# Four constant matrix products taken out of the second layer's gated recurrence

## The chip, the cores and the metric

The kernel runs on one core of a Trainium2 chip. The metric is the device time of one execution in microseconds (us), as the median over several runs. The engines are TensorE (PE in the views, with PEld for its weight loads), VectorE (DVE), ScalarE (ACT), GpSimd (POOL) and SyncE (SP, which here issues DMAs).

## What the reference computes

Two blocks of two layers each run over 512 tokens of width 1024 (the first block also has 256 context tokens). Each layer of the first block projects its normalized input, runs three mixers side by side (a Fourier mixer, attention, and a gated recurrence in both directions), projects their outputs back, and ends in a feed-forward part. The gated recurrence is the one that matters here. It keeps a state of 64 by 64 for each of four heads:

```python
# chunkwise S_t = diag(f_t) S_{t-1} + k_t v_t^T,  o_t = S_t^T q_t
s_new   = exp(last)[..., None] * s + einsum('bhsd,bhse->bhde', kc * exp(last - cum), vc)
o_inter = einsum('bhtd,bhde->bhte', qc * exp(cum), s)
att     = einsum('bhtd,bhsd,bhtsd->bhts', qc, kc, decay)   # decay between t and s
o       = o_inter + einsum('bhts,bhse->bhte', att, vc)
```

The normalization of each layer is scaled and shifted by modulation values, `silu(c) @ w_ada[l] + b_ada[l]`. Parts of that product are computed in the gaps of other stages; the recurrence of the second layer is one of these.

## The kernel before

Everything is written out by hand, one program per engine, with semaphores between them: a producer raises a counter under a name, and a consumer waits for it. TensorE, VectorE, ScalarE and GpSimd each work through their own list in order. SP issues the weight panels into two buffers, each when VectorE has split the panel before it.

The stage of the recurrence (`te_hgrn`, `ve_hgrn`, `gp_hgrn`, `ac_hgrn`, called with l = 0 and l = 1 for the two layers) handles blocks of 128 tokens. Inside a block the attention between tokens is built in levels. There are 14 units, two directions for each of seven block lengths. Unit u (called level u here) does this:

- TensorE (line 2004) multiplies raised keys with raised queries: in the second layer 32 matmuls in the trace, on 64 rows of the array, with 64 columns moved each, into two of the banks 0, 1, 4 and 5.
- VectorE takes the wanted squares out of the result under a mask (line 2282, two copies per level), and raises the queries for the level two units later (line 1928). GpSimd raises the keys for it (line 1936). Level u waits for both from level u - 2.
- VectorE also forms the products of the gates over blocks of doubled length (line 2251).

In the second layer the gaps between levels also hold modulation work. `panel_parts` (line 2085) multiplies a panel's two half pieces with the conditioning vector, into bank 7, on a quarter of the array's columns each, 16 matmuls in the trace; before it may write that bank again, ScalarE must have copied the former result out (line 2155). `panel_sums` (line 2098) adds the four quarters up, by matmuls that move two columns. The number of panels behind each level stands in a list:

```python
HG_STEPS = [[2], [2, 0, 2, 1, 2, 1]]     # layer 0; layer 1: ahead of level 0, behind levels 0 to 4
```

so in the second layer panels 2 and 3 follow level 1, panel 4 level 2, panels 5 and 6 level 3, panel 7 level 4, and their sums come a level later. The half pieces are loaded by SP (line 559) into six buffers, each when the parts that used the buffer before are done. Level 5 is followed by two self products (line 1978), which VectorE uses at line 2289.

Between the sums and the parts stands a call of `dense` (line 2076): one full product of a constant matrix with 512 columns of the queries into bank 7. The next parts open the bank anew, so nobody reads that product. Other calls of `dense` stand ahead of level 0, into bank 3.

Behind the levels come transposes of the keys (line 2018), the states, the outputs (lines 2055 and 2069) and the output projection (line 2388), and VectorE and ScalarE split the third weight panel of that projection (lines 573 and 568) in between.

Of the kernel before, what the change touches and what calls it, by code (L numbers as in the profile page):

```python
# [222 lines left out]
def program(nc, xT, cvec, cols, panels, ada_panels, w_four, lru_gates, mats, rope1, rope2, dft_x, dft_c, masks,  # L223
# [236 lines left out]
    def emit(te, ac, ve, gp, sp):  # L460
# [7 lines left out]
        def wait_bank(b):  # L468
            if b in emptied:
                signal, key = emptied[b]  # L470
                te.wait_ge(*signal[key])
# [71 lines left out]
        def summed_at(l, u):  # L543
            if u < 2:
                return dict(hgrn_steps(l))[-1] if u else []
            return dict(hgrn_steps(l)).get(u - 1, [])
# [1411 lines left out]
        def te_hgrn(l):  # L1958
# [13 lines left out]
            def self_products(fc):  # L1972
                if fc == 0:
                    te.wait_ge(*V[(name, "kq")])
                for a in range(0, N, BANK):
                    to = self_bank(l, fc) + a // BANK
                    wait_bank(to)
                    t = te.matmul(PS[:, to, 0:min(N, a + BANK) - a], BO, b["KQ"][:, fc, a:min(N, a + BANK)],
                                  start=True, stop=True)
                    bank(to, V, name, "self", fc)  # L1980
                T.up(t, (name, "self", fc))

            def level(u, sums=None):
                d, h = level_of(u)
                late, early = sides(d, h)
                if u < 2:
                    te.wait_ge(*V[(name, "QP", d)])
                    te.wait_ge(*keys_ready(l, d))
                else:
                    te.wait_ge(*G[(name, "raised", u - 2)])  # L1990
                    te.wait_ge(*V[(name, "raised", u - 2)])
                for g, (c0, c1) in enumerate(groups):
                    for hh in range(2):
                        wait_bank(level_bank(u, g, hh))
                    if g and sums:
                        sums(steps[-1], level_bank(u, g, 0), BANK // 2)
                    for x in range(2 * (c1 - c0)):
                        j, f = c0 + x // 2, x % 2
                        for hh in range(2):
                            r = slice(hh * HD, (hh + 1) * HD)  # L2000
                            to = level_bank(u, g, hh)
                            queries = b["QP"][d][r, f, j * P:(j + 1) * P].rearrange("p (b t) -> p b t", t=2 * h)
                            keys = early if h == HD else slice(0, P)
                            t = te.matmul(PS[keys, to, x * HD:(x + 1) * HD],  # L2004
                                          U[r, UFF + 2 * d + f, j * P + keys.start:j * P + keys.stop],
                                          queries[:, :, late], start=True, stop=True)
                    T.up(t, (name, "level", u, g))
                    for hh in range(2):
                        bank(level_bank(u, g, hh), A if h == HD else V, name, "pred", u, g, hh)
# [63 lines left out]
            def dense(to, n):  # L2073
                wait_bank(to)
                for _ in range(n):
                    te.matmul(PS[:, to, :], BO, U[:, UQ, 0:SEQ], start=True, stop=True)

            def panel_parts(m, to, at=0):
                if not at:
                    wait_bank(to)  # L2080
                for q in (2 * m, 2 * m + 1):
                    piece = q % len(b["pieces"])
                    te.wait_ge(*piece_landed[piece][(name, q)])
                    for k in range(4):
                        t = te.matmul(PS[k * 32:k * 32 + 32, to, at:at + 2 * P], cv[:, q % 2 * 4 + k, :],
                                      b["pieces"][piece][:, k, :], start=q % 2 == 0, stop=q % 2 == 1,
                                      skip_group_check=True)
                    T.up(t, (name, "half", q))
                bank(to, A, name, "parts", m)

            def panel_sums(ms, to, at):
                if not at:
                    wait_bank(to)
                for i, m in enumerate(ms):
                    te.wait_ge(*A[(name, "parts", m)])
                    for j in range(2):
                        a = at + 4 * i + 2 * j
                        t = te.matmul(PS[:, to, a:a + 2], b["hg_AD"][m % 2][:, j * P:(j + 1) * P], HM[:, 2:4],
                                      start=True, stop=True)
                    T.up(t, (name, "sum", m))  # L2100
                if not at:
                    bank(to, V, name, "mod", ms[-1])
# [9 lines left out]
            for u in range(UNITS):  # L2112
                level(u, panel_sums if l == 0 and u == 1 else None)
                if l and summed_at(l, u):
                    panel_sums(summed_at(l, u), 3, 0)
                if l and 0 < u < 5:
                    dense(7, 1)
                    for m in steps[u]:
                        panel_parts(m, 7)
                if u == 5:  # L2120
                    self_products(0)
                    self_products(1)
# [1599 lines left out]
        def tensor_program():  # L3722
            te_start()
            ended("st", B, T)
            for l in range(DEPTH):
                te_project(l)
                ended(f"wi{l}", B, T)
                te_fourier(l)
                ended(f"fo{l}", B, T)
                te_attention1(l)  # L3730
                ended(f"at{l}", B, T)
                te_hgrn(l)
                ended(f"hg{l}", B, T)
                te_out1(l)
                ended(f"wo{l}", B, T)
                te_ffn1(l)
                ended(f"ff{l}", B, T)
            for l in range(DEPTH):
                te_ffn2(f"a{l}", "b0.y" if l else "fin")
                te_in2(l)  # L3740
                if l == 0:
                    te_moba()
                    ended("mo", B, T)
                te_out2(l)
                te_ffn2(f"b{l}", f"out{l}")
            te_end()
# [262 lines left out]
```

## Time and profile before

| what | value |
|---|---|
| median of three runs | 3627.02 us (3626.42 to 3640.33) |
| the profiled execution's own time | 3632.25 us |
| its span, from first to last instruction | 3630.2 us |
| TensorE busy | 3518.1 us, 97% of the span |
| mean granted clock of TensorE | 0.982 of full speed |
| level 0 of the second layer's recurrence starts | 1275.11 us |
| its output projection starts | 1344.50 us |

The profiled execution is one more execution of the same program. Its span leaves out a little at both ends, so its own time is 2.05 us longer. Granted clock 1.00 is 2.4 GHz and 0.50 is 1.2 GHz.

### The profile page before, as it was taken

Reading aid. Unit: us, or ns where it says so; the run is one execution under the profiler, and the core shown is the slowest. Engines: PE = TensorE matmul, PEld = TensorE weight load, DVE = VectorE, ACT = ScalarE, POOL = GpSimd, SP = SyncE. Lnnn points to the kernel's source line nnn. Section 1 sums busy time; section 2 is a strip of 40 time slices with the busy share of each in tenths; the row PEclk is TensorE's granted clock in tenths of the full one; section 3 lists DMA queues with packets and bytes.
Section 4 is the critical chain, followed back from the end, with each engine's and each line's share of the span. In section 5 each row is a group of like instructions: output and inputs, shape, how many; then the busy total and the mean of one; then the engine's idle time right before and its main releaser. Section 6 shows DMA issues by size and latency. Waiting matters only on the chain.

```text
span 3630.2 us, 57175 instructions
## 1 busy us (share of the span) xinstructions
PE 3518.1 (97%) x23292; PEld 3099.0 (85%) x23292; DVE 2400.0 (66%) x3712; ACT 1513.5 (42%) x2468; POOL 242.0 (7%) x256
## 2 busy tenths in 40 slices
PE   8999999999999899999999999899999999999998
PEld 6866888999978677899889986789998999888997
DVE  6655866565652676577667776677677767567767
ACT  3235353332442634344434444534353434333434
POOL 0020400000001130000010003010001000011000
PEclk9999899999999989999999999999999999999999
DMA  6533012212221122233223322123232223312222
GB/s 261 192 116 121 2 65 84 85 59 87 87 91 59 41 86 93 87 111 106 105 76 111 107 106 86 47 83 98 101 115 87 93 103 113 116 70 86 95 100 93
DMA packets 81986, 346.91 MB, mean 96 GB/s; under 512 B 11024, under 2 KB 13200, under 8 KB 50752
## 3 DMA queue, kind: packets, MB, share of 16 engines
q1 hardware_dynamic: 70416, 305.30, 24.2%
q0 software_dynamic: 9008, 35.87, 2.8%
q8 instruction: 187, 3.06, 0.3%
q10 hardware_dynamic: 2304, 2.10, 0.2%
q14 instruction: 71, 0.58, 0.1%
HBM read 337.46 MB, written 2.10 MB: 94 GB/s over the span
## 4 chain that ended last, share of the span: by engine, by line
PE 78%; DVE 9%; ACT 3%; issue 3%; DMA 1%; POOL 1%; DVEq 0%; ACTq 0%; POOLq 0%
PE PS L2536 26%; PE PS L629 19%; PE PS L596 18%; PE PS L598 3%; PE PS L1377 2%; DVE WL L573 2%; PE PS L2388 2%; ACT WH L568 2%; PE PS L1393 1%; DVE nmax_a L1527 1%; PE PS L1432 1%; PE PS L940 1%; DMA raw<-in_panels 1%; PE PS L2004 1%; PE PS L2390 1%
## 5 line engine op out<-in xcount | busy, mean ns | idle before, releaser
L573 DVE TENSOR_TENSOR WL<-raw,WH 128x2048 fp32r<-128x2048 f32 x176 | 409.2, 2328 | 219.2 <-ACT WH L568 219.0
L568 ACT ACTIVATE WH<-raw 128x2048 fp32r<-128x2048 f32 x176 | 335.1, 1908 | 285.4 <-PE PS L596 155.8
L2701 DVE TENSOR_TENSOR SL<-raw,SH 128x512 fp32r<-128x512 f32 x264 | 180.1, 686 | 53.9 <-ACT SH L2616 44.1
L2536 PE MATMUL PS<-XH_ff,SH 128*128 128x384 f32 (+1 forms) x512 | 159.7, 312 | 0.0
L2536 PE MATMUL PS<-XL_ff,SH 128*128 128x384 f32 (+1 forms) x512 | 159.6, 312 | 0.0
L2536 PE MATMUL PS<-XH_ff,SL 128*128 128x384 f32 (+1 forms) x512 | 159.6, 312 | 0.0
L629 PE MATMUL PS<-XHq,WH 128*128 128x512 f32 (+1 forms) x448 | 157.1, 351 | 2.6 <-DVE XLq L3095 2.6
L629 PE MATMUL PS<-XHq,WL 128*128 128x512 f32 (+1 forms) x448 | 154.0, 344 | 0.0
L629 PE MATMUL PS<-XLq,WH 128*128 128x512 f32 (+1 forms) x448 | 153.9, 344 | 0.0
L2591 ACT ACTIVATE SH<-raw 128x1024 fp32r<-128x1024 f32 x88 | 92.6, 1053 | 113.4 <-PE PS L596 81.1
L2363 DVE SCALAR_TENSOR_TENSOR X<-PS,mod,X 128x512 f32<-128x512 f32 x104 | 63.4, 643 | 106.7 <-PE PS L598 56.7
L2536 PE MATMUL PS<-XH_b,SH 128*128 128x256 f32 x448 | 127.0, 283 | 0.0
L2536 PE MATMUL PS<-XH_a,SH 128*128 128x256 f32 x448 | 127.0, 283 | 0.0
L2536 PE MATMUL PS<-XL_b,SH 128*128 128x256 f32 x448 | 126.8, 283 | 0.0
L2536 PE MATMUL PS<-XL_a,SH 128*128 128x256 f32 x448 | 126.8, 283 | 0.0
L2536 PE MATMUL PS<-XH_b,SL 128*128 128x256 f32 x448 | 126.8, 283 | 0.0
L2536 PE MATMUL PS<-XH_a,SL 128*128 128x256 f32 x448 | 126.8, 283 | 0.0
L629 PE MATMUL PS<-XH_b,WH 128*128 128x256 f32 (+1 forms) x352 | 117.7, 334 | 2.6 <-DVE XL_b L3095 2.6
L596 PE MATMUL PS<-HH_ff,WH 128*128 128x512 f32 x304 | 119.2, 392 | 0.8 <-DVE X L2363 0.8
L629 PE MATMUL PS<-XH_a,WH 128*128 128x256 f32 (+1 forms) x352 | 117.7, 334 | 2.1 <-DVE XL_a L3095 2.1
L596 PE MATMUL PS<-HL_ff,WH 128*128 128x512 f32 x304 | 118.8, 391 | 0.0
L596 PE MATMUL PS<-HH_ff,WL 128*128 128x512 f32 x304 | 118.8, 391 | 0.0
(634 smaller groups left out, 11433.4 us busy)
## 6 DMA issues: line engine op xcount, KB each, us to landing
raw<-in_panels SPq DMA_DIRECT2D x202, 1024.0 KB, 4.8
raw<-in_panels SPq DMA_DIRECT2D x248, 256.0 KB, 3.3
ada_win<-in_ada_panels POOLq DMA_DIRECT2D x18, 1024.0 KB, 5.0
ada_at<-in_ada_panels SPq DMA_DIRECT2D x14, 1024.0 KB, 4.8
piece<-in_ada_panels SPq DMA_DIRECT2D x20, 512.0 KB, 6.3
ada_start<-in_ada_panels POOLq DMA_DIRECT2D x6, 1024.0 KB, 13.2
X<-in_xT SPq DMA_DIRECT2D x4, 768.0 KB, 9.1
FX<-in_dft_x POOLq DMA_DIRECT2D x2, 1024.0 KB, 5.8
```

Of the source, the lines that this page charges most:

```text
L568: H.up(ac.activation(WH[s].rearrange("p k n -> p (k n)"), raw[:, n % 2, :], ACT.Copy), n)
L573: L.up(ve.tensor_tensor(WL[s].rearrange("p k n -> p (k n)"), raw[:, n % 2, :], WH[s].bitcast(F32).rearrange("p k n -> p (k n)"), ALU.subtr ...
L596: t = te.matmul(PS[:, j, :], lhsT, x[:, k, 0:SEQ], start=st, stop=end)
L598: t = te.matmul(PS[:, 2 + j, 0:CTX], lhsT, x[:, k, SEQ:TOK], start=st, stop=end)
L629: t = te.matmul(PS[:, to, cols], w[s][:, k, j * P:(j + 1) * P], x(k)[:, cols], start=k == first and q == 0, stop=k == last and q == 2)
L940: t = te.matmul(PS[:, at + j, :], lhsT, x[:, k, 0:SEQ], start=st, stop=end)
L1377: m = te.matmul(PS[:, 2 * h + a // BANK, 0:min(BANK, nk - a)], Q(c, h, q0), K(c, h, k0 + a, min(BANK, nk - a)), start=True, stop=True)
L2363: t = ve.scalar_tensor_tensor(X[:, m, a:b], PS[:, 2 * q + j, 0:b - a], mod[:, l, m + g_col, q:q + 1], X[:, m, a:b], ALU.mult, ALU.add)
L2388: t = te.matmul(PS[:, to, :], w[s][:, k, cut], b[x][k][:, 0:SEQ], start=st, stop=end)
L2536: mm = te.matmul(PS[:, banks[f](i), 0:half], w[:, op(up, q), k * P:(k + 1) * P], b[x][t][:, k, :], start=first and k == 0 and r == 0, stop ...
L2591: A.up(ac.activation(SH_[:, op(up, 4):op(up, 4) + 2, :].rearrange("p q n -> p (q n)"), quarter(n, 0, 2), ACT.Copy), (up, "A1 high", i))
L2701: return ve.tensor_tensor(SL_[:, op(up, q), :], src, SH_[:, op(up, q), :].bitcast(F32), ALU.subtract)
```

## The change

The call of `dense` behind levels 1 to 4 of the second layer is left out. The parts, the sums, the self products and the calls of `dense` ahead of level 0 stay as they are, and so do the programs of all other engines. No value that reaches the output is touched.

```diff
                 if l and summed_at(l, u):
                     panel_sums(summed_at(l, u), 3, 0)
                 if l and 0 < u < 5:
-                    dense(7, 1)
                     for m in steps[u]:
                         panel_parts(m, 7)
                 if u == 5:
```

## Rows read from the trace of the kernel before

**Rows 1.** The page: busy time by engine, shares of the last chain

```profile
PE 3518.1 (97%) x23292; PEld 3099.0 (85%) x23292; DVE 2400.0 (66%) x3712; ACT 1513.5 (42%) x2468; POOL 242.0 (7%) x256
...
PE 78%; DVE 9%; ACT 3%; issue 3%; DMA 1%; POOL 1%; DVEq 0%; ACTq 0%; POOLq 0%
```

**Rows 2.** Chain that ended last, layer 1's levels: start us, us, engine, tile, line, count

```profile
1278.61 3.68 PE PS L2004 x32
1282.28 1.79 PE PS L2098 x8
1284.08 1.92 PE PS L2076 x2
1285.99 1.91 PE PS L2085 x16
...
1287.92 0.39 ACT AD_hg L2155
...
1288.36 1.16 PE PS L2085 x16
1289.52 1.93 PE PS L2004 x32
1291.45 0.98 PE PS L2098 x8
1292.44 0.96 PE PS L2076 x2
1293.40 1.00 PE PS L2085 x16
...
1296.34 0.54 PE PS L2098 x4
...
1304.29 1.00 PE PS L2085 x16
...
1307.76 1.82 PE PS L1978 x4
...
1311.57 0.04 DVE QP L1928
```

**Rows 3.** Loads of pieces and panels: issues in SP's timeline, and time to landing

```profile
1294.03 0.80 SPq L559 DMA_DIRECT2D piece<-in_ada_panels  x2
1294.88 25.48 SPq L507 DMA_DIRECT2D raw<-in_panels  x2
...
DMA to landing us min/median/max: 3.8/6.3/9.4
```

**Rows 4.** Stretches of the second layer's levels: length, busy by engine, PEclk, DMA share

```profile
1275.00:1278.40 3.40, 2.00 (x32) 1.86 (x32) 3.37 (x6) 3.38 (x7) 0.00 (x0) 0.99 0.77 245
1278.40:1284.00 5.60, 5.39 (x41) 5.28 (x41) 4.82 (x6) 1.55 (x3) 3.63 (x2) 0.50 0.07 26
1284.00:1288.60 4.60, 4.10 (x23) 1.22 (x26) 4.49 (x7) 0.38 (x1) 1.23 (x1) 0.50 0.05 20
...
1297.70:1302.30 4.60, 4.10 (x66) 2.73 (x65) 2.27 (x4) 0.77 (x2) 1.11 (x1) 1.00 0.81 309
...
1309.50:1315.90 6.40, 5.97 (x101) 5.72 (x100) 5.78 (x13) 3.47 (x4) 4.11 (x3) 1.00 0.00 0
1315.90:1323.20 7.30, 6.74 (x64) 6.55 (x62) 7.30 (x8) 0.00 (x0) 4.50 (x3) 0.50 0.31 94
```

**Rows 5.** Timeline of VectorE and GpSimd in layer 1's levels

```profile
1296.38 0.69 DVE L1928 TENSOR_TENSOR QP<-QP,tot 128x512 f32<-128x512 f32 x1 [0.25 <-PE PS L2004]
...
1302.39 0.69 DVE L1928 TENSOR_TENSOR QP<-QP,tot 128x512 f32<-128x512 f32 x1 [2.42 <-PE PS L2004]
...
1302.44 2.13 POOL L1936 TENSOR_TENSOR U<-U,tot 128x768 f32<-128x768 f32 x1 [3.62 <-PE PS L2004]
```

**Rows 6.** The view of stretches, for the first layer's levels

```profile
361.00:367.00 6.00, 5.23 (x84) 5.05 (x84) 4.78 (x4) 5.94 (x9) 0.31 (x1) 1.00 0.01 3
367.00:393.50 26.50, 23.90 (x214) 23.52 (x214) 26.36 (x33) 1.39 (x2) 13.94 (x8) 0.50 0.00 1
```

## Prediction

> **What bounds the kernel.** I read the page first, then the chain that ended last through the second layer's recurrence, then a table of short stretches for that stage, and last the queues of the engines that feed TensorE. The page says that TensorE is busy for 97% of the span and carries 78% of the chain [rows 1]. The change touches about 35 us of 3630, so what counts is which engine sets the pace there. From 1278.61 to 1311.57 the chain is almost nothing but TensorE, piece behind piece: level, sums, dense product, parts, next level [rows 2]. At 1311.57, when level 6 has ended, it passes to VectorE for some levels, so there TensorE is not the bound, but VectorE's work is released by TensorE ending level 6. A shift of level 6 is therefore a shift of all that follows. Behind this stage the panel loads on SP wait for VectorE's splits (the two issues from 1294.88 on lie 25 us apart, [rows 3]), so they move with the compute and hold no gain back.
>
> The clock is the second thing to see. The table gives TensorE 1.00 (2.4 GHz) until about 1278.4, 0.50 (1.2 GHz) from there to 1288.6, 1.00 in the six stretches from there to 1315.9, of which two stand in the rows, and 0.50 again behind that [rows 4]. The same level of 32 matmuls takes 3.68 us at the low clock and 1.93 at the high one, and 16 matmuls of parts 1.91 and 1.00 [rows 2]. So four products that nobody reads have two sides: they cost path time, and they are work that may hold the clock.
>
> **What is removed.** One call of dense is one matmul in the code and two in the trace. Four calls stand behind levels 1 to 4, all on the chain with no gap before or behind: 1.92 us behind level 1, at the low clock, and three at the high clock, 0.96, 0.96 and 0.97 us; the row of 0.96 stands for these three [rows 2]. Together 4.81 us. Bank 7 is written by the dense product and then by the first parts on the same engine, so the wait for the bank moves to the parts and costs nothing new. No DMA, no wait and no other engine's instruction is removed or added.
>
> **What the first one gives.** Without it the parts of panel 2 start at 1284.08 instead of 1285.99. ScalarE must copy them out before panel 3's parts may write the same bank: 0.46 us from the end of the parts at 1287.90 to 1288.36, with 0.39 us of ScalarE in it [rows 2], kept. Panel 3's parts then start at 1286.45. I let the clock rise at the same moment as before, 1288.6, because the engine has been given as much work of nearly the same kind since 1284.1 (1.91 + 1.91 us of parts for 1.92 us of dense and 1.91 us of parts). Panel 3's parts then run wholly at the low clock, 1.91 us instead of 1.16, and level 2 starts at 1288.36 instead of 1289.52, with its first 0.24 us at the low clock, which costs 0.12. Gain: 1.16 - 0.12 = 1.04 us, not 1.92. Bounds: if the rise moves forward with the work, the whole 1.92; if it comes only when the next level and its sums have run at the low clock (1.75 + 0.81 us more than at the high one, from 3.68 against 1.93 and 1.79 against 0.98), 1.04 - 2.56 = -1.5, a loss.
>
> **What the other three give.** If the clock holds, each is plain path: 2.89 us. TensorE then asks for its inputs sooner, and three feeders could be late. GpSimd raises the keys of a level in about 2.1 us, and the result is wanted two levels later; in the row shown it had waited 3.62 us for TensorE, so it has slack [rows 5]. VectorE had 0.25 us of idle before raising the queries of level 3 but 2.42 before level 4's [rows 5]; level 3 ends 1.04 + 0.96 = 2.0 us earlier and VectorE's work ahead of it, released by the end of level 2, only 1.04, so it would lag by 2.0 - 1.04 - 0.25 = 0.7 us. Only level 5, two units on, asks for that result, and the lag is gone behind level 4. The pieces of panels 5 to 7 are loaded when the parts ahead of them are done, so their issue moves with the change: the last two are issued at 1294.03 and just behind, and used from 1304.29 [rows 2, 3]. A piece lands 3.8 to 9.4 us after its issue [rows 3]. With all issues about 2 us and the last uses about 4 us earlier, the use of panel 7's pieces comes near 1304.3 - 3.9 = 1300.4 and their latest landing, by the 9.4, near 1294.0 - 2.0 + 9.4 = 1301.4. I cost this at nothing, by the median of 6.3, with 1.0 us as the upper bound.
>
> **Does the clock hold?** For it: behind the self products TensorE ran levels alone from 1309.5 to 1315.9, 5.97 us busy of 6.40, and the clock stood at 1.00 until the end of that stretch [rows 4]. In the changed kernel no stretch without parts or self products is longer than a level and its sums, 1.93 + 0.98 = 2.9 us, in levels 2 to 5. The stretch 1297.7 to 1302.3 is two parts and a level, no dense product, and stood at 1.00. Against it: the clock fell at 1278.4 behind a stretch of 3.4 us with 2.00 us of level in it and the rest idle, and in layer 0, where no parts stand between the levels, it fell 6 us into the levels and stayed at 0.50 for 26.5 us [rows 4, 6]. So levels alone do not hold the clock for good; with parts between them they probably do, which no row shows over several units.
>
> The Trainium skill ("TensorE: Matmul & The Clock Gate", Part 1 on the clock gate) puts it that the low rate is the default and activity releases it. That rule speaks against taking work away here, and it is the mechanism of rivals 2 and 3 below; the rise at 1288.6, behind 4.1 us of work in a stretch of 4.6, agrees with it. By it alone the sum would be that of rival 3, by the rows it is the one that follows.
>
> **Sum.** -1.04 - 2.89 = -3.93 us. The profiled execution took 3632.25 with a span of 3630.2, so it becomes 3628.3 with a span of 3626.3. It lies 5.2 us above the median of the three runs shown, 3627.02, and I subtract from that: 3623.1 us. Alone this case spans -4.8 (all four at their rows) to -1.5 (rise somewhat later, pieces 1.0 us late): 3622 to 3625.5.
>
> **Rivals.**
> Rival 1, the gain is hidden. VectorE or the pieces take the place of the products, and level 6 ends when it did: 3627. For it: VectorE's slack at level 3 is only 0.25 us. Against it: 2.42 us of idle at level 4 and GpSimd's 3.62 [rows 5].
>
> Rival 2, one more dip. The clock falls once more in levels 2 to 5 and comes back with the two parts behind level 3 or with the self products. The dip in this stage from 1278.4 to 1288.6 held 5.39 + 4.10 = 9.5 us of busy TensorE at half speed [rows 4]; a second one like it costs half of that, 4.7 us. 3623.1 + 4.7 = 3627.8.
>
> Rival 3, on the other side: the clock does not rise at all at 1288.6 and stays low until the self products, as in layer 0 [rows 6]. Then panel 3's parts cost 0.75 more, four levels 1.75 each (7.0), the sums 0.81 twice and 0.54 twice (2.7), the parts of panels 4 to 7 0.91 each (3.6), the self products up to 1.8 more (1.82 at the high clock) [rows 2]. That is 15.9 us, less the 4.81 removed: 11.1 us slower, 3638. It decides from the point at which the low stretch holds more than about 8 us of TensorE's work in excess of before, since each costs half of itself. For it: layer 0. Against it: parts stand between all these levels, and the clock rose here behind parts and one dense product.
>
> That the change does not do what it says can be left out: the four rows are there and nothing reads them.
>
> **Chances.** My forecast 0.62, rival 1 0.10, rival 2 0.18, rival 3 0.08, anything else 0.02. The likeliest case gives 3623.1. For 8 in 10 I reach from below the full 4.81 us, with some scatter of the runs (the three differ by 0.6 us, one lies 13 us up), over rivals 1 and 2 to a few us above them, and leave rival 3 out: 3619 to 3634. Half a per cent, 18 us, is about what a measurement of this kernel tells from no change; no case reaches it on either side, so faster and slower keep only what scatter may give: 0.02 and 0.03, and 0.95 between.
>
> **What would show it.** The profile of the changed kernel should have level 2 starting near 1288.4, no PE piece between sums and parts, level 6 ending about 3.9 us earlier (near 1307.6), VectorE's chain behind it unchanged in length, and the clock at 1.00 from about 1288.6 to about 1312 or 1316. The step on the first product is wrong if the rise moves by more than a microsecond; the step on the other three if the levels 2 to 5 show 3.7 us instead of 1.9, or if idle time of TensorE appears before parts (late pieces) or before level 5 (late queries). The forecast is wrong as a whole if the clock is low anywhere between 1289 and 1308, or if a later stage falls into another clock pattern merely because everything comes 4 us sooner.

## The result: 0.22% slower, and the profile after

Over 20 executions each, the changed kernel took 3639.31 us (median; 3622.57 to 3652.74) and the kernel before 3629.43 (3625.66 to 3640.33). The ratio is 1.0022, with a 95% interval from 1.0013 to 1.0031. I had forecast 3623.1 and a range that ended at 3634.

The two profiled executions themselves lie close together, 3631.4 us of span against 3630.2, so the stage has to be read by itself. In the changed one it starts 4.75 us earlier, by differences ahead of any changed instruction (level 0 starts at 1270.36 against 1275.11), and the output projection starts at 1344.25 against 1344.50: the stage takes 4.5 us more. All of it, and a little over, comes before the end of level 6: from the start of level 0 to there it is 41.5 us against 36.5, and behind it the stage is 0.5 us shorter. These 4.5 us are not the whole of the 9.9 us between the medians: the profiled execution, at 3633.45, is the third fastest of the 20, and where the slower ones lost the rest no profile shows.

The page of the changed kernel, busy time by engine and the shares of the last chain, answers to [rows 1] and shows nothing of this:

```profile
PE 3517.2 (97%) x23284; PEld 3099.1 (85%) x23284; DVE 2401.9 (66%) x3712; ACT 1512.8 (42%) x2468; POOL 243.4 (7%) x256
...
PE 79%; DVE 9%; ACT 3%; issue 3%; POOL 1%; DMA 0%; DVEq 0%; ACTq 0%; POOLq 0%
```

Eight matmuls are gone, and TensorE is busy for 0.9 us less in all, not 4.8: the rest of its work took longer. The chain that ended last in the same stage answers to [rows 2] (start us, us, engine, tile, line, count):

```profile
1273.86 3.68 PE PS L2004 x32
1277.54 1.79 PE PS L2098 x8
1279.34 1.91 PE PS L2085 x16
...
1281.27 0.39 ACT AD_hg L2154
...
1281.71 1.65 PE PS L2085 x16
1283.36 1.93 PE PS L2004 x32
1285.29 0.98 PE PS L2098 x8
1286.27 1.78 PE PS L2085 x16
1288.05 3.61 PE PS L2004 x32
1291.66 0.94 PE PS L2098 x4
1292.60 1.91 PE PS L2085 x16
...
1294.97 1.84 PE PS L2085 x16
1296.82 1.93 PE PS L2004 x32
1298.75 0.98 PE PS L2098 x8
1299.73 1.59 PE PS L2085 x16
1301.32 3.61 PE PS L2004 x32
1304.93 0.94 PE PS L2098 x4
1305.87 3.62 PE PS L1978 x4
1309.49 2.34 PE PS L2004 x32
...
1311.85 0.04 DVE QP L1928
```

Levels 3 and 5 take 3.61 us and levels 2 and 4 take 1.93; the self products take 3.62 us where they took 1.82. Up to the end of level 6 nothing is waited for that was not waited for before. The table of stretches (length, busy time of PE, PEld, DVE, ACT and POOL, granted clock, DMA share, GB/s) says why, and answers to [rows 4]:

```profile
1272.70:1282.90 10.20, 8.53 (x68) 6.45 (x72) 9.29 (x12) 2.87 (x5) 4.88 (x2) 0.50 0.24 76
1282.90:1286.40 3.50, 3.50 (x52) 2.99 (x48) 2.46 (x6) 0.38 (x1) 1.02 (x1) 0.99 0.71 204
1286.40:1296.60 10.20, 9.69 (x84) 6.03 (x76) 7.23 (x11) 0.77 (x2) 3.71 (x2) 0.50 0.82 303
1296.60:1300.00 3.40, 3.40 (x52) 3.09 (x52) 0.92 (x4) 0.38 (x1) 1.16 (x1) 1.00 0.04 12
1300.00:1310.20 10.20, 10.20 (x64) 6.55 (x56) 4.99 (x10) 1.05 (x3) 3.11 (x2) 0.50 0.01 2
```

The clock rises to 2.4 GHz behind level 1 as before, but falls to 1.2 GHz again twice before level 6, although TensorE is busy for 3.50 of 3.50 and 3.40 of 3.40 us ahead of these falls. In the kernel before it stayed at 1.00 from 1288.6 to 1315.9.

One profile is one execution. The other executions carry a mean granted clock each, and it goes with the time: in the 20 executions of the changed kernel the correlation is -0.93, and 0.001 of mean clock is worth 2.9 us. The slowest (3652.74) had 0.975 and the fastest (3622.57, close to the time that I had forecast) 0.984.

### The profile page after: what moved, and what is told of

Its sections match the earlier page's. It is cut to its first block, busy times and chain, and to the rows that moved or that the text cites. A ratio compares the mean times of both kernels' runs of the same rounds, so it can differ in the third digit from the quotient of the medians.

```text
span 3631.4 us, 57159 instructions
## 1 busy us (share of the span) xinstructions
PE 3517.2 (97%) x23284; PEld 3099.1 (85%) x23284; DVE 2401.9 (66%) x3712; ACT 1512.8 (42%) x2468; POOL 243.4 (7%) x256
## 4 chain that ended last, share of the span: by engine, by line
PE 79%; DVE 9%; ACT 3%; issue 3%; POOL 1%; DMA 0%; DVEq 0%; ACTq 0%; POOLq 0%
PE PS L2535 27%; PE PS L629 19%; PE PS L596 19%; PE PS L598 3%; PE PS L1377 2%; PE PS L2387 2%; DVE WL L573 2%; ACT WH L568 1%; PE PS L1393 1%; DVE nmax_a L1527 1%; PE PS L1432 1%; PE PS L2004 1%; PE PS L940 1%; PE PS L2389 1%; PE PS L1717 0%
```

## The experiments

Three theories, of which one was mended on the way. Theory 1: the four products kept the clock up, and without them it falls within the levels. Theory 2: they only spaced the pieces out. Theory 3: the time moved elsewhere. All kernels below were timed against the kernel before, and the table gives the ratio with its interval. Clock is the mean over the timed executions of the mean granted clock; kernels of one group ran on one chip, with the kernel before at 0.9823 in the first and second group and 0.9830 in the third. The last two columns are of the one profiled execution: the time from the start of level 0 to the end of the state outputs (69.5 us in the kernel before, 74.0 in the changed one), and how much of the time from level 0 to the end of the self products was at 0.50 (10.2 and 29.9 us).

| group, kernel | median us, before | ratio | clock | stage | at 0.50 |
|---|---|---|---|---|---|
| 1 changed, again | 3638.78, 3632.81 | 1.0018 [1.0007, 1.0028] | 0.9795 | 73.9 | 30.1 |
| 1 quarter-wide products | 3631.32, 3632.81 | 0.9997 [0.9988, 1.0005] | 0.9822 | 68.7 | 10.2 |
| 1 products behind 2 and 4 | 3636.59, 3632.81 | 1.0011 [0.9999, 1.0024] | 0.9804 | 67.1 | 10.2 |
| 1 products behind 1 and 3 | 3632.92, 3632.81 | 1.0001 [0.9992, 1.0010] | 0.9825 | 67.3 | 10.2 |
| 2 pauses in their place | 3644.55, 3629.79 | 1.0041 [1.0029, 1.0053] | 0.9770 | 84.1 | 38.8 |
| 2 each product twice | 3632.79, 3629.79 | 1.0005 [0.9997, 1.0014] | 0.9832 | 71.5 | 6.8 |
| 2 filled waits | 3625.61, 3629.79 | 0.9987 [0.9978, 0.9996] | 0.9841 | 66.4 | 3.4 |
| 2 filled waits and late products | 3624.33, 3629.79 | 0.9985 [0.9977, 0.9994] | 0.9849 | 63.9 | 3.4 |
| 3 products behind 2, 3 and 4 | 3632.16, 3628.54 | 1.0006 [0.9997, 1.0015] | 0.9815 | 76.5 | 27.3 |
| 3 product behind 1 alone | 3628.48, 3628.54 | 0.9996 [0.9988, 1.0005] | 0.9826 | 67.4 | 10.2 |
| 3 filled waits, none of the four | 3627.05, 3628.54 | 0.9999 [0.9987, 1.0010] | 0.9816 | 71.3 | 23.3 |
| 3 filled waits, behind 1 and 3 | 3624.80, 3628.54 | 0.9986 [0.9978, 0.9995] | 0.9841 | 64.1 | 3.4 |

**The changed kernel once more**, with no edit.

> The changed kernel once more, for a second profile and for a time beside the runs below. Theory 1 (the four products kept TensorE's clock at 2.4 GHz, and without them it falls to 1.2 GHz again within levels 2 to 5 and the self products): the granted clock is 0.50 for at least 7 us in all between the start of level 2 and the end of the self products, at places that need not be those of the first profile, and level 0's start to level 6's end takes 39 to 46 us, against 36.5 in the kernel before; 5 to 12 us slower than before. Theory 2 (the products only spaced the pieces out, and without them a feeder, the half pieces or GpSimd's raised keys, is waited for): TensorE is idle before parts or levels 3 to 5 for some 4 us more than before, at 1.00. Theory 3 (the stage costs no more and the time moved elsewhere): the stage is 4 us shorter and other stages are longer.

As theory 1 had it: 73.9 us of stage, and the clock at 0.50 in the same pattern (1286.1 to 1296.3 and 1299.7 to 1310.0). No new idle of TensorE, against theory 2, and the stage is longer, against theory 3. This profiled execution, at 3631.81, is again one of the fastest, the second of 12. Over the executions it was 6.1 us slower in the mean than the kernel before, at a clock 0.0028 lower. At 2.7 to 2.9 us for 0.001 (the slopes of the two kernels in this group) that clock is worth 7.6 to 8.1 us, so by this estimate the change would have gained 1.5 to 2 us at an equal clock.

**Quarter-wide products.**

```diff
+            def thin(to):
+                wait_bank(to)
+                te.matmul(PS[0:32, to, :], BO[:, 0:32], U[:, UQ, 0:SEQ], start=True, stop=True)
 ...
-                    dense(7, 1)
+                    thin(7)
```

> The four products stay in place and as long, but with 32 columns of the constant matrix in place of 128, so that a quarter of the array is used (the result stays unread). Theory 1: the time of the products comes back (about 4 to 7 us on the path, by the clock they run at) and the clock falls as in the changed kernel, so it is slower than the changed kernel by about 3 to 7 us, 10 to 17 us over the kernel before. Theory 2: the spacing is back, so the time is that of the kernel before within 2 us and the clock holds. Theory 3: as the kernel before.

My theory 1 as it stood was wrong here: the time is that of the kernel before, and the clock held from 1283.9 to beyond the self products (they end at 1305.12):

```profile
1273.70:1283.90 10.20, 9.02 (x58) 6.20 (x58) 9.29 (x12) 2.44 (x4) 4.87 (x2) 0.50 0.11 45
1283.90:1305.10 21.20, 20.23 (x244) 13.86 (x244) 13.99 (x26) 2.30 (x6) 9.03 (x4) 1.00 0.61 199
```

One rival can be weighed here. The first fall of the clock comes at another moment in each profile: 3.3 us behind the start of level 0 in the kernel before, 2.3 us in both profiles of the changed kernel, so the later falls could belong to that moment and not to the missing products. Here it came 2.4 us behind that start (1273.7 against 1271.30), nearly as in the changed kernel, and the clock held all the same.

The time is also what theory 2 had said, so the next run had to part the two. Theory 1b keeps the clock as the cause and drops the width: the products count as work of TensorE, however few columns of the array they use.

**Pauses in the place of the products.** TensorE waits where the product stood, for a copy on ScalarE.

The second part of the edit is in ScalarE's program, ahead of its copies of the parts; `...` marks what is left out here.

```diff
-                    dense(7, 1)
+                    te.wait_ge(*A[(name, "pause", u)])
 ...
             for m in range(2, sum(HG_STEPS[l])):
+                if l and m in (2, 4, 5, 7):
+                    ac.wait_ge(*T[(name, "sum", {2: 1, 4: 3, 5: 4, 7: 6}[m])])
+                    ac.wait_ge(*A.now())
+                    A.up(ac.activation(U[:, UG, 0:N], U[:, UG, 0:N], ACT.Copy), ...)
                 panel_parts(m, 7)
```

> In the place of each of the four products TensorE waits for a copy of 512 columns that ScalarE makes in place once the sums are done (about 0.6 us, so some 0.8 us of idle TensorE); the work is that of the changed kernel otherwise. Theory 1b (the products hold the clock because they are work of TensorE, however few columns of the array they use): the clock falls in levels 2 to 5 at least as in the changed kernel, and the idle comes on top, 8 to 14 us slower than before. Theory 2 (it is the spacing of the pieces that counts): the time of the kernel before within 2 us, and no more low clock in the stage than there.

Spacing does not help; it is the worst of all runs. TensorE's timeline of it, with the idle time ahead of each piece in brackets:

```profile
1286.16 2.00 PE L2004 MATMUL PS<-QP,U 64*128 64x64 f32 x32
1288.09 1.05 PE L2098 MATMUL PS<-HM,AD_hg 128*128 128x2 f32 x8
1289.87 1.94 PE L2085 MATMUL PS<-piece,cv 128*32 128x256 f32 x16 [0.72 <-ACT U L2171]
1291.73 3.68 PE L2004 MATMUL PS<-QP,U 64*128 64x64 f32 x32
1295.34 1.01 PE L2098 MATMUL PS<-HM,AD_hg 128*128 128x2 f32 x4
1297.07 1.94 PE L2085 MATMUL PS<-piece,cv 128*32 128x256 f32 x16 [0.72 <-ACT U L2171]
```

and its stretches:

```profile
1285.70:1289.10 3.40, 3.40 (x52) 2.85 (x43) 1.73 (x4) 0.38 (x1) 0.84 (x1) 1.00 0.66 237
1289.10:1317.70 28.60, 25.94 (x183) 17.69 (x182) 12.56 (x23) 3.43 (x7) 8.14 (x4) 0.50 0.30 109
1317.70:1343.80 26.10, 25.14 (x258) 24.55 (x259) 19.55 (x28) 4.83 (x7) 13.48 (x8) 0.50 0.12 42
```

The pieces stand apart by 0.72 us of idle, nearly the length of a product, and the clock falls behind level 2 and does not come back until 1343.8. Theory 2 is out, and theory 1b stands, though the loss of 0.41% is a little above its upper end.

**Each product twice** (`dense(7, 2)`).

> Each of the four products twice. Theory 1b: the clock already holds with one in most executions, so the second costs its own length, 0.96 us three times and 1.0 to 1.9 behind level 1: 2 to 5 us slower than before; a little less where it spares a fall. Theory 2: the same. It prices a product where the clock holds, which is the gain that the change was expected to give.

0.05% slower, with an interval that holds no change; 2.0 us longer in the profiled stage. TensorE's timeline shows each pair behind levels 2 to 4 at 1.96 us, where the single product took 1.10 or 1.11. Where the clock holds anyway, a product is plain path in this profile, as my sum had it; over the executions a higher mean clock (0.9832) stands beside it, which may give part of the price back.

**Products behind levels 2 and 4 only, and behind levels 1 and 3 only** (`if u in (2, 4):` and `if u in (1, 3):`).

> Only the products behind levels 2 and 4 stay, where one panel's parts follow a level; those behind levels 1 and 3, where two follow, are left out. Theory 1: the places with least work between levels are covered, the clock falls seldom between level 2 and the self products, and two products (1.0 to 1.9 and 0.96 us) are saved: 0 to 3 us faster than before. Theory 2: half of the loss of the changed kernel is left, 3 to 5 us slower than before. Theory 3: half of the loss too.

> Only the products behind levels 1 and 3 stay. Theory 1: behind levels 2 and 4 one panel's parts alone stand between two levels and their sums, and the clock falls there in most executions: 3 to 8 us slower than before, most of the loss of the changed kernel. Theory 2: half of the loss, 3 to 5 us, as for the products behind levels 2 and 4. Theory 3: half of the loss too.

Neither came as I had it, and the order looks reversed. With those behind 1 and 3 the time is that of before; with those behind 2 and 4 it is 0.11% longer, with an interval that just reaches no change and overlaps that of the other. In both profiled executions the clock held. But the one with products behind 2 and 4 is the second fastest of its 12, which scatter from 3627.16 to 3645.63 at a lower mean clock (0.9804 against 0.9823): that fits a clock that fell in the slow ones, which have no profile. So I split the four by my own two steps.

**Without the first, and with the first alone** (`if u > 1:` and `if u == 1:`).

> Only the product behind level 1, which runs at the low clock, is left out. Theory 1b with my first step: the clock rises at about the same moment on parts alone and holds behind levels 2 to 5 on the three products: 0 to 2 us faster than before. Theory 1b with the first step wrong (the clock that has just risen on parts alone falls again at once): 1 to 5 us slower.

> The product behind level 1 stays, the three at the high clock behind levels 2 to 4 are left out. My second step (plain path, 2.89 us): 2.9 us faster than before. Theory 1b: the clock falls within levels 2 to 5 as in the changed kernel, perhaps one unit later: 3 to 9 us slower than before, most of the change's loss.

Neither differs measurably from the kernel before, so in the median neither of my two gains is there alone. Nor is the loss: either the first product or the other three bring the time back to that of before, within the interval. The two profiles come from opposite ends of the scatter, the second slowest execution without the first product (3636.74) and the fastest with the first alone (3620.84). Without the first product the clock, in this execution, does not rise at the parts at all but only 27.3 us behind its fall. Its row in the view of stretches:

```profile
1277.30:1304.60 27.30, 26.67 (x184) 18.07 (x184) 17.70 (x25) 2.49 (x7) 9.58 (x4) 0.50 0.49 159
```

TensorE's timeline in that stretch:

```profile
1282.58 1.93 PE L2085 MATMUL PS<-piece,cv 128*32 128x256 f32 x16
1285.02 1.94 PE L2085 MATMUL PS<-piece,cv 128*32 128x256 f32 x16 [0.50 <-ACT AD_hg L2156]
1286.88 3.68 PE L2004 MATMUL PS<-QP,U 64*128 64x64 f32 x32
1290.49 1.86 PE L2098 MATMUL PS<-HM,AD_hg 128*128 128x2 f32 x8
1292.22 2.05 PE L2076 MATMUL PS<-U,M 128*128 128x512 f32 x2
```

That is rival 3, for two of its four levels (2 and 3). With the first alone the clock rose and held in the profiled execution:

```profile
1284.50:1303.90 19.40, 18.01 (x238) 13.10 (x240) 16.99 (x24) 1.93 (x6) 8.02 (x4) 1.00 0.60 215
```

The stage took 67.4 us, 2.1 less than before. The mean clock over the timed executions, 0.9826 against 0.9830, differs too little to say how often it holds. In the three kernels that left products out and held the clock in their profile (behind 2 and 4, behind 1 and 3, behind 1 alone), the first fall came 3.0 to 3.5 us behind the start of level 0, not 2.3 as in the changed kernel. There the moment may be what differs, and no run parts the two.

**The waits ahead of levels 0 and 1 filled.** TensorE idles there for VectorE's queries; two more products go into the idle time.

```diff
             if l:
-                dense(3, 1)
+                dense(3, 2)
             for u in range(UNITS):
                 ...
+                if l and u == 0:
+                    dense(3, 1)
```

> The kernel before with one more product in each of the two stretches in which TensorE waits for the queries (1.05 us ahead of level 0 and 1.50 us ahead of level 1). Theory 1b: the two products cost no path time, and the clock does not fall, or falls later, around level 1; where it holds, level 1 takes 1.93 in place of 3.68 us, its sums 0.98 in place of 1.79, the product and the parts behind 2.0 us less: 3 to 5 us faster than before. Theory 2: no change within 1 us.

0.13% faster. The clock falls later, at 1277.4, and for 3.4 us in place of 10.2; in its timeline level 1 runs at the high clock and TensorE's waits shrink to 0.18 and 0.44 us:

```profile
1268.48 1.88 PE L2076 MATMUL PS<-U,M 128*128 128x512 f32 x4
1270.55 2.00 PE L2004 MATMUL PS<-QP,U 64*128 64x64 f32 x32 [0.18 <-DVE QP L2234]
1272.49 1.12 PE L2076 MATMUL PS<-U,M 128*128 128x512 f32 x2
1274.05 2.00 PE L2004 MATMUL PS<-QP,U 64*128 64x64 f32 x32 [0.44 <-DVE QP L2234]
1275.99 1.05 PE L2098 MATMUL PS<-HM,AD_hg 128*128 128x2 f32 x8
```

**The fill, and products behind levels 8 to 10 too** (`if l and 8 <= u <= 10: dense(7, 1)`).

> As the run with the two filled waits, and one more product behind each of levels 8, 9 and 10, where VectorE sets the pace. Theory 1b: the clock holds there too, or falls later, so that level 11, the last two levels and the first transposes, which run at the low clock in the kernel before (about 7 us at 0.50), take 2 to 4 us less: 5 to 9 us faster than before in all. Theory 2: no change, or slower by up to 3 us if the products stand in VectorE's way.

0.15% faster, at the lower end of the 5 to 9 us. In the profiled execution the stage has lost its late low stretch (1.00 from 1302.5 to 1338.9), and takes 63.9 us against 66.4 with the fill alone. The medians of the two differ by 1.3 us in executions that scatter by 3, so what the late products add is not shown.

**The fill without the four, and with the first and third.**

> The changed kernel (no product behind levels 1 to 4) with the two waits ahead of levels 0 and 1 filled by products. Theory 1b: the clock comes into level 2 at 2.4 GHz in more executions, but levels 2 to 5 have the same thin work, so it falls there: 0 to 7 us slower than before, between the changed kernel and the filled one, with at least 10 us at 0.50 between level 0 and the self products in the profile. A rival (the loss hangs only on the low clock that level 1 leaves behind): as fast as the filled kernel or 2 to 4 us faster than it.

> The filled kernel with the products behind levels 1 and 3 alone. Theory 1b: those two held the clock in the kernel without the fill, so two products of 0.96 us are saved at most: 3 to 6 us faster than the kernel before, within 2 us of the filled one. If products behind levels 2 and 4 are what holds: slower than the filled one by 3 us or more.

Without the four the filled kernel falls back to the time of before (0.9999), and its profile has the clock at 0.50 for 23.3 us ahead of the self products' end; so the loss does not hang on the low clock of level 1 alone: in that profile level 1 ran at the high clock, in 2.00 us. With the products behind levels 1 and 3 it is 0.14% faster than before, as fast as the filled one with all four. The three filled kernels that keep some of the products (all four, all four and the late ones, the first and third) are faster than the kernel before.

## Why the prediction was wrong

**The price of what is removed** stands, as a price on the path while the clock holds. Doubling the products made the stage 2.0 us longer even though it spent 3.4 us less at 0.50 up to the self products' end. And in the profile with the first product alone, in which the clock held, the stretch from the start of level 2 to the end of level 6 took 20.28 us (1285.53 to 1305.81) against 22.05 before: of the 2.89 us, 1.77 were gained, and a wait of 0.89 us (see the feeders) took most of the rest.

**The first product's step** (rise at the same moment, gain 1.04 us) came out near its size in the profiled execution: from the start of level 1 to the start of level 2 it is 9.50 us, against 10.91, so 1.41 gained. The moment was not quite the same: the clock rose within panel 3's parts (1.65 us, where I had 1.91), some 9.1 us behind the start of level 1 where it had been 10.0. It is not sure, though: without that product the rise failed to come in another profile, for 27.3 us, which I had put at 0.08.

**The step that failed** is "If the clock holds, each is plain path: 2.89 us", which rested on "with parts between them they probably do". The clock did not hold, and the sign that I had named for it, 3.7 us in place of 1.9, came in levels 3 and 5. From the start of level 2 to the end of level 6 the kernel before took 22.05 us (1289.52 to 1311.57, [rows 2]), and the changed one 28.47 (1283.36 to 1311.83). Term by term: two levels at 3.61 in place of 1.93, +3.4; the parts of panels 4 to 7 at 1.78, 1.91, 1.84 and 1.59 in place of about 1.0, +3.0; the sums behind levels 3 and 5 at 0.94 in place of 0.54, +0.8; the self products, +1.8; level 6 at 2.34 in place of 1.96, +0.4. That is 9.4, less the 2.89: +6.5, and 6.42 is what the stretch shows. It is the mechanism of rivals 2 and 3, between them in size in this execution: two dips where rival 2 had one, and less than rival 3's one long one.

My arguments for the clock were rows that did not bear the weight. That levels alone ran at 1.00 from 1309.5 to 1315.9 [rows 4] was true, and they had the self products, 1.82 us without a gap, just ahead of them. That two parts and a level stood at 1.00 from 1297.7 to 1302.3 was true, with a dense product on each side. The rows against, the fall at 1278.4 and layer 0's 26.5 us at 0.50 [rows 4, 6], were the ones that repeated themselves. The rule of the Trainium skill ("TensorE: Matmul & The Clock Gate", Part 1 on the clock gate), that the low rate is the default and activity releases it, was given its own rival and too small a chance; the run with pauses agrees with it: idle in the products' place left the clock low until 1343.8. The two falls behind TensorE busy without a gap, 3.50 of 3.50 and 3.40 of 3.40 us, do not agree with it if busy time is taken for activity.

**The feeders** cost nothing where the clock falls, since TensorE then asks later, not sooner. Where it holds they do show: with the first product alone TensorE waited 0.89 us for VectorE within the self products, a piece of rival 1.

```profile
1302.73 1.12 PE L1978 MATMUL PS<-KQ,M 128*128 128x512 f32 x2 [0.89 <-DVE mod L1046]
```

**The range** left out rival 3, at 0.08, and held rival 2 for a loss of 0.8 us. Two more dips, which I had not priced, stand in both profiles of the changed kernel. The median came out near rival 3's 3638, but that is no support for its long dip: neither profile has it, and the stage cost 4.5 us there, not 11.1. What the median execution did stays open. Of the 16.2 us between forecast and median, 2.4 are the base: I subtracted from 3627.02, the median of three, and 20 executions gave 3629.43. Only the fastest of the 20 executions came in at the forecast, and it had the highest clock.

## What to carry to other kernels

Work whose result nobody reads is not dead if TensorE's clock depends on it: before such a product goes, or a thin stage is left to itself, look for the granted clock in neighbouring stretches that lack it, and trust the ones that fell. Where TensorE waits anyway, the same products cost no path time and can gain some, as in the filled waits (0.13% with the four products kept; without them, the filled kernel only came back to the time of before). Time such a change over many executions and beside the mean clock of each, since one profile shows one pattern of falls.

## What the runs showed of the hardware that was not expected

A product on 32 columns of the array held the clock as well as one on 128 (10.2 us at 0.50 up to the self products' end, as before). And TensorE busy without a gap did not hold it: in the changed kernel it fell at 1300.00 behind 3.40 us busy of 3.40, with the end of parts, a level, sums and the beginning of parts in them, and without the first product it stayed at 0.50 for 27.30 us with TensorE busy for 26.67.

VectorE's raising of the queries, 0.69 us in [rows 5], can take about three times as long when GpSimd has begun to raise keys just ahead of it. The kernel before has one of 2.00 us in its last chain, at 1319.93, beside one on GpSimd that started at 1319.31. In the kernel with the first product alone two took 2.34 and 2.12 us; of the second, just ahead of TensorE's wait of 0.89 us, VectorE's timeline has

```profile
1300.49 2.12 DVE L1928 TENSOR_TENSOR QP<-QP,tot 128x512 f32<-128x512 f32 x1
```

and GpSimd's, at the same time:

```profile
1300.43 1.63 POOL L1936 TENSOR_TENSOR U<-U,tot 128x768 f32<-128x768 f32 x1 [2.28 <-PE PS L2004]
```

GpSimd starts 0.06 us ahead and ends at 1302.06, and VectorE's instruction ends 0.55 us after that, as if it had waited and then run. In [rows 5] the order is the other way round: VectorE starts 0.05 us ahead and takes 0.69 us, and GpSimd takes 2.13 us, where the same level's took 1.64 in the kernel with the first product alone. The Trainium skill ("SBUF — State Buffer", "Who interferes with whom") says that a VectorE instruction with two SBUF inputs contends with a GpSimd one that reads SBUF, over a shared port pair that it calls an exclusive lock, and that issue order decides who blocks. These rows agree, though no run here tried it by itself.
